# One gate block, cut in four parts, between the tiles of the narrow projection

### What does this kernel compute?

```python
h = rmsnorm(x, attn_norm)
proj = h @ w_in
qa, ka, va, cq, ckv, kpe, glog = jnp.split(proj, cuts, axis=-1)   # 512, 128, 128, 256, 128, 32, 2048 columns
...
qb = (rmsnorm(cq, q_a_norm) @ w_qb).reshape(Bsz, S, B_HEADS, B_QK_DIM)
kv = (rmsnorm(ckv, kv_a_norm) @ w_kvb).reshape(Bsz, S, B_HEADS, NOPE_DIM + B_V_DIM)
...
qb = rmsnorm(qb, b_q_norm)          # per head, then the rotary part is turned
kb = rmsnorm(kb, b_k_norm)
yb = causal_block_attention(qb, kb, vb) @ w_ob
gates = jax.nn.sigmoid((glog + b_gate).astype(jnp.float32)).astype(x.dtype)
ga, gb = gates[..., :D_MODEL], gates[..., D_MODEL:]
return (ga * ya + gb * yb) @ w_o
```

### What was edited?

In TensorE's list the first gate block leaves its place behind `mla(1)` and is spread over the last four turns of the projection loop, two of its eight matmuls behind each narrow tile. The second, third and fourth block move one place ahead in the latent stage: there were two blocks behind `mla(3)`, and now there is one. ScalarE's list follows: the tanh of the first block stands ahead of the latent stage, the others one place ahead. The two functions `gate_matmul` and `gate` are defined earlier and are otherwise unchanged.

```diff
 ScalarE
+                    gate_tanh(0)
                     mla_rows(0)
                     mla_rows(1)
-                    gate_tanh(0)
+                    gate_tanh(1)
                     mla_T(0)
                     mla_rows(2)
-                    gate_tanh(1)
+                    gate_tanh(2)
                     mla_T(1)
                     mla_rows(3)
...
-                    gate_tanh(2)
                     gate_tanh(3)
                     mla_T(2)
                     mla_T(3)
 TensorE
...
                             project_narrow(i)
+                            for k in range(2):
+                                gate_matmul(2 * (i - 2 * TT) + k)
                         project_T(i - 2)
                     project_T(3 * TT - 2)
                     project_T(3 * TT - 1)
...
                     mla(0)
                     mla(1)
-                    gate(0)
+                    gate(1)
                     mla_T(0)
                     mla(2)
-                    gate(1)
+                    gate(2)
                     mla_T(1)
                     mla(3)
-                    gate(2)
                     gate(3)
                     mla_T(2)
                     mla_T(3)
```

More of the change, by code:

```diff
@@ L864, in project_T, with gate_matmul, gate @@
                         ins.then_inc(tpj, 1)
+                    def gate_matmul(i):
+                        q, k = divmod(i, KD)
+                        slot_, col, _, _, _, b = gate_job(q)
+                        if q % 4 == 0 and k == 0:
+                            pe.wait_ge(w_in_dma[("g0", "g2", "g1", "g3")[q // 4]], 16)
+                        if k == 0:
+                            if q == MLA_JOBS:
+                                pe.wait_ge(p2_te, 16)
+                            elif q > MLA_JOBS:
+                                pe.wait_ge(ge, q - 1)
+                            elif q > 0:
+                                pe.wait_ge(ge, q)
+                        w = slot(slot_).rearrange("p (k n) -> p k n", k=KD)
+                        ins = pe.matmul(b[:, :], w[:, k, col:col + P], hT[:, k, :],
+                                        start=k == 0, stop=k == KD - 1)
+                        if k == KD - 1:
+                            ins.then_inc(gates_ps, 1)
+                    def gate(q):
+                        for k in range(KD):
+                            gate_matmul(q * KD + k)
                     x_T(0)
```

### What did one profiled run look like?

One profiled execution on the slowest core, in us unless ns is written; L12 is line 12 of the kernel. 1 busy time (PEld: TensorE's weight loads), 2 busy tenths in 40 slices (PEclk: granted clock), 3 DMA queues, 4 the chain that ended last, 5 costly groups with the idle time before them and its releaser, 6 DMA issues. The chain is left out here.

```text
span 1399.2 us, 15132 instructions
## 1 busy us (share of the span) xinstructions
PE 1188.8 (85%) x5332; PEld 676.2 (48%) x5332; DVE 549.4 (39%) x1139; ACT 453.3 (32%) x1085; POOL 339.2 (24%) x340
## 2 busy tenths in 40 slices
PE   3889999989995999888459899999899859998772
PEld 3664454457773444323147545445577734442220
DVE  2436773348523222111163467533493332221113
ACT  5214453352120333223152235433530213332220
POOL 3622000007401232221145220000372013232210
PEclk9999999999995999999869999999999769999996
DMA  7250310121447999999821221101306469999995
GB/s 255 71 96 11 140 46 16 60 92 49 180 158 278 391 408 410 411 411 412 320 108 61 61 90 61 61 1 61 121 20 270 184 264 409 410 411 412 410 394 203
DMA packets 89434, 287.82 MB, mean 206 GB/s; under 512 B 16365, under 2 KB 21572, under 8 KB 80128
## 3 DMA queue, kind: packets, MB, share of 16 engines
q1 hardware_dynamic: 74432, 263.35, 49.3%
q0 software_dynamic: 10240, 16.82, 3.3%
q10 hardware_dynamic: 4672, 6.53, 1.3%
HBM read 278.78 MB, written 24.64 MB: 217 GB/s over the span
## 5 line engine op out<-in xcount | busy, mean ns | idle before, releaser
L1196 PE MATMUL bank<-expert_gate_up,xeT 128*64 128x512 f32 x1024 | 244.7, 620 | 41.8 <-DMA expert_gate_up<-w_exp_up_dram 38.8
L942 PE MATMUL bank<-hT,ring 128*128 128x512 f32 x512 | 253.4, 603 | 2.5 <-ACT gate_tanh L584 1.6
L1643 DVE TENSOR_TENSOR gu<-bank,gu_half 64x512 f32<-64x512 f32 x64 | 43.7, 683 | 341.9 <-ACT gu_half L753 341.9
L1196 PEld LDWEIGHTS bank<-expert_gate_up,xeT 128*64 128x64 f32 x1024 | 82.0, 142 | 194.8 <-issue 132.6
L1740 POOL DMA_INDIRECT y_rows<-y_expert,idx_scatter x64 | 64.8, 1013 | 325.0 <-ACT y_expert L773 272.5
L1218 PE MATMUL bank<-expert_down,heT 128*64 128x512 f32 x512 | 124.0, 601 | 9.1 <-issue 2.1
L1721 POOL TENSOR_TENSOR w_oab_lo<-ring,w_oab_hi 128x512 fp32r<-128x512 f32 x32 | 46.1, 1460 | 303.1 <-ACT w_oab_hi L677 303.1
L753 ACT ACTIVATE gu_half<-bank 64x512 f32<-64x512 f32 x64 | 38.0, 593 | 240.6 <-PE bank L1196 240.6
L942 PEld LDWEIGHTS bank<-hT,ring 128*128 128x128 f32 x512 | 83.9, 191 | 64.2 <-issue 58.7
L1735 POOL DMA_INDIRECT gathered<-h_rows,idx_gather x64 | 65.9, 1029 | 77.3 <-DVE idx_scatter L1634 48.1
L1446 DVE TENSOR_REDUCE unit_stats<-bank 128x1 f32<-128x128 f32 (+3 forms) x64 | 31.4, 491 | 125.2 <-PE bank L1001 125.2
(11 more groups left out here) (193 smaller groups left out, 1957.7 us busy)
## 6 DMA issues: line engine op xcount, KB each, us to landing
expert_gate_up<-w_exp_gate_dram SPq DMA_DIRECT2D x64, 1024.0 KB, 18.2
expert_gate_up<-w_exp_up_dram SPq DMA_DIRECT2D x64, 1024.0 KB, 22.2
expert_down<-w_exp_down_dram SPq DMA_DIRECT2D x64, 1024.0 KB, 21.8
ring<-w_in_dram SPq DMA_DIRECT2D x12, 2048.0 KB, 8.0
ring<-w_o_dram SPq DMA_DIRECT2D x4, 2048.0 KB, 11.0
y_loaded<-y_rows SPq DMA_DIRECT2D x8, 1024.0 KB, 8.9
ring<-w_oa_dram SPq DMA_DIRECT2D x4, 1024.0 KB, 12.2
ring<-w_ob_dram SPq DMA_DIRECT2D x2, 2048.0 KB, 8.0
```

The lines of the kernel that those rows point to most:

```text
L942: ins = pe.matmul(b[:, :], w[:, k, col:col + P], hT[:, k, :], start=k == 0, stop=k == KD - 1)
L1196: ins = pe.matmul(bank[2 + e % 2][n * SLOTS:(n + 1) * SLOTS, :], xeT[:, e % 2, c, n * SLOTS:(n + 1) * SLOTS], w[:, n * 4 + c], start=c == ...
```

### What were the times without the change?

| | before |
|---|---|
| median of 3 runs | 1403.81 us (1402.01 to 1405.63) |
| profiled execution, its own time | 1401.0 us |
| its span | 1399.2 us |
| TensorE busy | 1188.8 us, 85% of the span |
| VectorE, ScalarE, GpSimd busy | 549.4, 453.3, 339.2 us |
| mean granted clock of TensorE | 0.937 |
| gate matmuls (line 942) | 253.4 us busy over 512 instructions |

### What did the forecast say?

TensorE sets the pace most of the time in the changed stretch, with short waits for VectorE. Per layer 4.3 - 1.6 + 0 + 1.7 = 4.4 us, 8.8 us for two layers: 1412.5 us, range 1408 to 1416.5.

### Did it help?

Run time stayed within half a per cent, up by 0.26%.

| | before | after |
|---|---|---|
| median | 1403.81 us (11 runs, 1400.77 to 1405.63) | 1406.88 us (11 runs, 1405.0 to 1409.05) |
| ratio, 95% interval | | 1.0026 (1.0017 to 1.0036) |
| span of the profiled execution | 1399.2 us | 1405.7 us |
| TensorE busy | 1188.8 us | 1183.2 us |
| mean granted clock | 0.937 | 0.936 |

The kernel became 3.1 us slower. That is 0.26%, where 8.8 us had been forecast. Each matmul of the gate blocks stands as two records in the timelines, so a block of eight is x16 and a quarter of one is x4.

The account below looks back on a forecast made before the run.

Parts of the forecast that it names:

- Moved matmuls against filled waits: Narrow projection's end: 2.7 of 3.9 us waits filled, latent stage 4.3 us later, 1.6 us returned by clock, net 2.7.
- One gate block fewer in the latent stage saves nothing: Latent stage: VectorE and GpSimd lead to the last transposes, so TensorE waits 8.7 us and the stage gets no shorter.
- The clock behind that wait: Latent stage, behind TensorE's 8.7 us wait: the clock falls once more, costing 1.6 to 1.8 us, counted as 1.7.
- Sum for the stretch: Projection's end and latent stage, per layer: 4.3 - 1.6 + 0 + 1.7 = 4.4 us later.
- the two terms above: Per layer: net 2.7 us later from moved matmuls and filled waits, and 1.7 us for the clock behind the long wait.
- Everything behind is started by this work and shifts with it: Everything after the latent stage: claimed to shift with the delay, 4.4 us per layer, 8.8 us for two layers.
- the shorter fall: First latent block, behind the narrow projection's waits: granted clock 0.62 for 4.3 us, of which full clock gives back 1.6.

Follow-up runs that it names:

- the repeat: Changed kernel run again without edit, against the kernel before beside it: 1408.15 us against 1402.29, ratio 1.0039 (1.0029 to 1.0050).
- The second pair: Second traces of the kernel before and the changed kernel, neither edited: spans 1402.57 and 1406.45 us.
- the three other traces with the old order: Kernel before unedited again, with five extra matmuls per layer, and with 1.3 us extra in layer 1: 1402.80, 1409.89 and 1403.52 us.

### Why was the prediction wrong?

The direction was right, and so was the kind of every effect in the stretch that the change touches. What failed was the last step, that everything behind shifts with it: 8.8 us of delay were forecast, and the code behind, in which nothing was changed, gave 3.7 us back.

- **Moved matmuls against filled waits: right in kind, too large.** The forecast had the latent stage start 4.3 us later, the rest of the 7.0 us gate block being absorbed by TensorE's waits for VectorE at the end of the narrow projection, and 1.6 us given back by a clock that no longer falls behind these waits. The first latent block started 3.5 us later in the first layer and 3.9 in the second, counted from the first narrow tile. It took 2.85 us where it had taken 4.46 (4.27 to 4.54 in the second layer). At its end the delay was 1.9 and 2.3 us, against 2.7 forecast. The waits of 1.78, 1.69 and 0.44 us had become 1.10 and 0.44.
- **One gate block fewer in the latent stage saves nothing: right.** From VectorE's taking of the last rows to the last transposes it is 17.58 us before and after. TensorE's wait ahead of them grew from 0.93 to 8.81 us, where 8.7 were forecast.
- **The clock behind that wait: right in kind, too small.** 1.7 us per layer were forecast. The granted clock was 0.51 over the first 5.8 us of work behind it, and the delay rose from 1.9 and 2.3 us to 4.2 and 4.4, so the fall cost 2.3 and 2.2 us. With the same gate block moved between the last two sets of transposes, so that the wait came earlier and other waiting took up the slow matmuls, this stretch took 2.3 and 1.9 us less.
- **Sum for the stretch: 4.4 us per layer forecast, 4.22 and 4.44 measured** in the first pair of traces, 8.7 us for both layers. That it came out so close is in part luck: the two terms above were 0.4 to 0.8 us too large and 0.5 to 0.6 too small. In the repeat it was 3.3 and 4.6 us.
- **"Everything behind is started by this work and shifts with it": wrong.** Attention and mixing, of which no instruction was changed, took 248.8 us in all four layers of the two traces of the kernel before, and 246.9 to 247.0 in all four of the changed one. That is 1.8 to 1.9 us given back per layer, 3.7 in all. This is the main cause of the small outcome. Most of it, 1.7 us in the first layer and 1.6 in the second, is one fall of the clock in the mixing stage, behind a wait of 1.98 us for VectorE: the granted clock was 0.57 over the 4 us behind that wait before, and 1.00 after, with the wait as long as ever.

That this is a matter of when the wait comes, and not of the new order of the gate blocks, is shown from both sides. With the old order and five extra matmuls per layer, the second layer's mixing stage took 51.50 us without the fall, where the old order had otherwise taken 53.0 to 53.1. With the new order and 2.2 us of extra matmuls in the first layer, the fall was back in both layers and the stage took 53.06 and 53.00 us. With 1.3 us of extra matmuls in the kernel before, the fall stayed in both layers, where I had expected it to go; so the moment decides, but I could not say in advance which one. The transfers and the experts are not where the time went: a delay of 4.0 to 4.15 us per layer, put into the kernel before, left 7.1 us at the end (ratio 1.0051, 1.0034 to 1.0069, so 4.8 to 9.7 us), and 8.2 less the 1.7 of that kernel's one lost fall is 6.5, inside the interval.

The Trainium skill, page TensorE: Matmul & The Clock Gate, Part 1 on the HAM clock gate, says of the slow matmuls at a kernel's start that their number varies from run to run, with the phase of the activity monitor. The traces agree in that the work at half rate behind the same waits of the projection was 3.3 us in one trace of the kernel before and 4.9 us in the other. The fall in the mixing stage, on the other hand, was the same in both traces of each kernel. All of this is known for the traced executions alone; no run shows how often an untraced one has the fall.

What is left: the stretches of the first pair of traces add up to 4.9 us (4.22 + 4.44 - 1.86 - 1.87), with 1.1 us more in the expert stages and 0.5 at the front making the 6.6 between their spans of 1399.2 and 1405.7 us. The second pair is 3.9 us apart. The difference is mostly in the kernel before, whose own executions vary: in its second trace the front was 0.9 us longer, the fall behind the projection's waits covered 4.9 us of work instead of 3.3 in the first layer (83.59 against 82.62 us), and the expert stage was 1.2 us longer. The forecast took the shorter fall for typical, and so gave too little back for a clock that stays up; the three other traces with the old order had the longer one in their first layer. That is a smaller error of the same sum, about 1 us in one layer. The trace that the forecast was made from was also of a quick execution, 1401.0 us against a median of 1403.8. The medians say 3.1 us (ratio 1.0026, 1.0017 to 1.0036) and in the repeat 5.9 us (1.0039, 1.0029 to 1.0050); the traces' mean of 5.2 lies between. How much of the first figure is session noise stays open.

### What carries over to other kernels?

Before moving work into a wait, look at what ended the time where the work came from: if another engine's chain ends the stage, taking work off TensorE there only opens a longer wait, and a clock fall behind it. A long wait is cheapest ahead of work that is itself followed by a wait. And do not carry a delay through to the end of a kernel as it stands: where short waits are followed by a half-rate stretch in one trace, read a second trace or a shifted kernel, and give each such stretch its 1.6 to 1.9 us as range.

### What did the runs show of the hardware?

A wait of 1.98 us in otherwise dense work was enough for half-rate matmuls behind it, about 3.4 us of them (an estimate from a clock of 0.57 over 4.0 us), and yet the same wait left the clock at 1.00 in 5 of 16 layers traced. In the changed kernel it did so four times out of four and in the kernel before never, so it looked like an effect of the change. One kernel's repeat was no protection: both of its traces agreed, and only a kernel that was shifted on purpose told the two apart. A second wait, of 2.55 us late in attention, behaved alike: a clock of 0.57 to 0.64 over the 4 us behind it in 14 of the 16 layers, and 1.00 in the other two, one with the last gate block between the last transposes and one with 2.2 us of extra matmuls. So attention and mixing together took either 248.8 us, with both falls, or 246.9 to 247.2 us, with one of them, and nothing between in all 16 layers.
